# Attention heads written out and read in place, factors folded into scores, values and keys; input projection in blocks of 512 and 392 columns

**Profiler page.** The page is one execution under the profiler, slowest core; times in us unless marked ns, Lnnn a source line. Parts: engine busy times, 40 slices in busy tenths (PEclk is TensorE's granted clock), DMA queues, the critical chain, the costliest instruction groups (busy, mean ns, idle before and its releaser), DMA issues.

```text
span 2990.2 us, 36429 instructions
## 1 busy us (share of the span) xinstructions
PE 2947.8 (99%) x13441; PEld 2437.6 (82%) x13441; DVE 1762.4 (59%) x2204; ACT 1381.3 (46%) x1627; POOL 1.7 (0%) x10
## 2 busy tenths in 40 slices
PE   8999999999999999999999999999999999999999
PEld 7888777788888888888888887787888888888887
DVE  6577756576644554554575777656766554545454
ACT  4445554554444444444444455445544444444443
POOL 0000000000000000000000000000000000000000
PEclk9999999999999999999999999999999999999999
DMA  7656655575666666666666666556766666666655
GB/s 233 187 177 183 177 180 170 185 251 185 189 190 189 190 188 187 187 194 192 194 188 179 181 188 183 170 167 201 235 190 185 192 187 188 190 188 189 192 193 170
DMA packets 291250, 567.04 MB, mean 190 GB/s; under 512 B 18968, under 2 KB 61792, under 8 KB 291168
## 3 DMA queue, kind: packets, MB, share of 16 engines
q1 hardware_dynamic: 283872, 540.54, 60.5%
q10 hardware_dynamic: 7296, 25.44, 2.3%
HBM read 551.23 MB, written 14.68 MB: 189 GB/s over the span
## 4 chain that ended last, share of the span: by engine, by line
PE 94%; DVE 3%; ACT 1%; issue 1%; ACTq 0%; DVEq 0%; DMA 0%; PEld 0%; PEldq 0%
PE acc L368 60%; PE acc L373 30%; PE acc L391 1%; DVE small L1082 1%; PE acc L400 1%; DVE w_lo L1082 1%; PE acc L547 1%; PE acc L398 1%; ACT nat L708 0%; PE acc L406 0%; ACT w_hi L708 0%; PE acc L411 0%; DVE tmp L1082 0%; DVE arena L1082 0%; DVE nat L1082 0%
## 5 line engine op out<-in xcount | busy, mean ns | idle before, releaser
L1082 DVE TENSOR_TENSOR w_lo<-w_raw,w_hi 128x1024 fp32r<-128x1024 f32 x1024 | 1250.9, 1225 | 1138.3 <-ACT w_hi L708 1131.7
L708 ACT ACTIVATE w_hi<-w_raw 128x1024 fp32r<-128x1024 f32 x1024 | 1085.0, 1060 | 1536.2 <-PE acc L373 1522.0
L368 PE MATMUL acc<-w_hi,opa_hi 128*128 128x512 f32 (+1 forms) x2368 | 941.7, 398 | 1.8 <-DVE opa_lo L1153 1.8
L368 PE MATMUL acc<-w_hi,opa_lo 128*128 128x512 f32 (+1 forms) x2368 | 923.6, 390 | 0.0
L368 PE MATMUL acc<-w_hi,opb_hi 128*128 128x512 f32 x1728 | 676.9, 392 | 0.0
L368 PE MATMUL acc<-w_hi,opb_lo 128*128 128x512 f32 x1728 | 674.2, 390 | 0.0
L373 PE MATMUL acc<-w_lo,opa_hi 128*128 128x512 f32 (+1 forms) x2368 | 633.4, 389 | 0.0
L368 PEld LDWEIGHTS acc<-w_hi,opa_hi 128*128 128x128 f32 x2368 | 446.3, 188 | 96.4 <-issue 7.7
L373 PEld LDWEIGHTS acc<-w_lo,opa_hi 128*128 128x128 f32 x2368 | 444.7, 188 | 92.6 <-DVE w_lo L1082 0.2
L368 PEld LDWEIGHTS acc<-w_hi,opa_lo 128*128 128x128 f32 x2368 | 446.4, 189 | 88.3
L373 PE MATMUL acc<-w_lo,opb_hi 128*128 128x512 f32 x1728 | 462.3, 389 | 0.0
(11 more groups left out here) (144 smaller groups left out, 1013.4 us busy)
## 6 DMA issues: line engine op xcount, KB each, us to landing
w_raw<-in_w_gate_up_dram SPq DMA_DIRECT2D x352, 512.0 KB, 3.6
w_raw<-in_w_in_dram SPq DMA_DIRECT2D x192, 512.0 KB, 3.6
w_raw<-in_w_down_dram SPq DMA_DIRECT2D x176, 512.0 KB, 4.6
w_raw<-in_w_in_dram SPq DMA_DIRECT2D x160, 500.0 KB, 3.7
w_raw<-in_w_branch_dram SPq DMA_DIRECT2D x64, 512.0 KB, 4.9
w_raw<-in_w_out_dram SPq DMA_DIRECT2D x64, 512.0 KB, 4.3
gate_store<-nat ACTq DMA_DIRECT2D x24, 512.0 KB, 4.6
arena<-gate_store ACTq DMA_DIRECT2D x24, 512.0 KB, 5.4
```

The lines of the kernel that those rows point to most:

```text
L368: pe.matmul(bank(pair, t, width), op[j][:, kt + k, t * P:(t + 1) * P], w_hi[:, s, k, 0:width], start=(first and k == 0 and j == 0), stop=F ...
L708: return act.activation(out, in_, ACT.Copy, scale=scale)
L1082: return dve.tensor_tensor(out, a, b, op)
```

**Old kernel.**

- time, median of 3 runs: 2988.26 us (2986.01 to 2994.48)
- the profiled execution's own time: 2991.95 us
- span of the profiled execution: 2990.2 us
- TensorE (PE) busy: 2947.8 us, 99%
- TensorE weight load (PEld) busy: 2437.6 us, 82%
- VectorE (DVE) busy: 1762.4 us, 59%
- ScalarE (ACT) busy: 1381.3 us, 46%
- mean granted TensorE clock: 0.997
- chain that ended last: PE 94%, DVE 3%, ACT 1%, issue 1%

**Computes.**

```python
h = _rmsnorm(x, attn_norm[l])
(a_q, a_k, a_v, b_q, b_k, b_v, i_q, i_k, i_w, c_q, c_kv, c_kr, gates) = _split_cols(h @ w_in, IN_WIDTHS)
...
aq = _rope(_rmsnorm(a_q.reshape(bsz, seq, 2 * A_HEADS, A_QK_DIM), a_q_norm), a_rot)   # 4 heads, 2 maps of 64
a_o = _diff_attention(aq[..., 0, :], aq[..., 1, :], ak[..., 0, :], ak[..., 1, :], av, lam)
a_o = (_rmsnorm(a_o, a_sub_norm) * (1.0 - lam_init)).reshape(bsz, seq, A_OUT)
...
b_o = _dsa_attention(bq, bk, b_v, iq, ik, iw).reshape(bsz, seq, B_OUT)   # 4 heads of 128, keys chosen by 8 index heads
...
cq = _rope(_rmsnorm(c_q.reshape(bsz, seq, C_HEADS, C_QK_DIM), c_q_norm), C_ROPE_DIM)   # 8 heads, 64 + 128
kv = (_rmsnorm(c_kv, c_kv_norm) @ w_kv_b).reshape(bsz, seq, C_HEADS, C_NOPE_DIM + C_V_DIM)
k_nope, c_v = kv[..., :C_NOPE_DIM], kv[..., C_NOPE_DIM:]
k_rope = jnp.broadcast_to(c_kr[:, :, None, :], (bsz, seq, C_HEADS, C_ROPE_DIM))
ck = _rope(_rmsnorm(jnp.concatenate([k_rope, k_nope], axis=-1), c_k_norm), C_ROPE_DIM)
c_o = _dense_attention(cq, ck, c_v, C_QK_DIM ** -0.5).reshape(bsz, seq, C_OUT)
...
merged = g[:, :, 0] * (a_o @ w_a) + g[:, :, 1] * (b_o @ w_b) + g[:, :, 2] * (c_o @ w_c)
x = x + merged @ w_out
h = _rmsnorm(x, ffn_norm[l])
gate, up = jnp.split(h @ w_gate_up[l], 2, axis=-1)
x = x + (jax.nn.silu(gate) * up) @ w_down[l]
```

**Patch.**

- The first ten blocks of the input projection are nine of 512 columns and one of 392, in place of ten of 500.
- The loops over A and C heads of TensorE, ScalarE and VectorE are written out.
- The copies of A's, B's and the index heads' rows to `small` go: TensorE transposes them from `proj`. The index keys and `bk` are transposed once a layer, not four times.
- For C, the query's norm factor goes into the scores (per row), the value's norm factor into the transposed probabilities (per key), and the query's gain into the key's gain. The rotated parts of the queries are computed inside the A heads, those of the keys once per four heads. A C head has 4 transposes, and 4 more for every two heads, in place of 8. The keys are scaled in place (`stage_k`), one head ahead.
- The C keys' factors are computed in two halves. The output norm of A is done head by head inside the C heads, not after them.

```diff
-PC = GATES // 10
 PROJ1, PROJ2 = 6, 4
+STUB = GATES - (PROJ1 + PROJ2 - 1) * N
...
+        qk_n, qk_r = part(0, 512), part(512, 512)
+        iq_t, bq_t, ik_t = part(1024, SEQ), part(1280, SEQ), part(1536, SEQ)
+        ik_rows = part(1792, NT * P).rearrange("p (t n) -> p t n", t=NT)
+        rope_q = part(2048, 2 * NT * C_ROPE).rearrange("p (f t n) -> p f t n", f=2, t=NT)
+        qr_all = proj[:, :, IQ:IQ + C_HEADS * C_ROPE]
+        kr_all = proj[:, :, AK:AK + C_HEADS * C_ROPE]
...
-                    unit(units(l, 0), m, win, l, m, 0, PC)
+                    unit(units(l, 0), m, win, l, m, 0, N)
...
-                        unit(n, m, win, l, m, (PROJ1 + PROJ2 - 1) * PC - c * PC, PC)
+                        unit(n, m, win, l, m, (PROJ1 + PROJ2 - 1 - c) * N, N if c else STUB)
...
-            pool.memset(raw[:, :, :, PC:N], 0.0).then_inc(pool_const, 1)
...
                         def pair_t():
-                            pe.wait_ge(i_staged, h + (e + 1))
                             if last:
                                 pe.wait_ge(ckv_lo, l + 1)
+                            if h + e == l * PROJ2:
+                                pe.wait_ge(i_staged, l + 1)
+                                for t in range(NT):
+                                    pe.transpose(acc[:, 4, SEQ + t * P:SEQ + (t + 1) * P], ik_rows[:, t], ident[:, :])
+                                    pe.transpose(acc[:, 5, t * P:(t + 1) * P], proj[:, t, BK:BK + P], ident[:, :])
+                            at = IQ + (i * 2 + e) * P
                             for t in range(NT):
-                                pe.transpose(acc[:, 4, t * P:(t + 1) * P], bq_rows[:, t], ident[:, :])
-                                pe.transpose(acc[:, 4, SEQ + t * P:SEQ + (t + 1) * P], ik_rows[:, t], ident[:, :])
-                                mm = pe.transpose(acc[:, 5, t * P:(t + 1) * P], proj[:, t, BK:BK + P], ident[:, :])
+                                mm = pe.transpose(acc[:, 4, t * P:(t + 1) * P], proj[:, t, at:at + P], ident[:, :])
                             mm.then_inc(i_t, 1)
...
                         def a_t():
-                            pe.wait_ge(A["staged"], h + (e + 1))
-                            for m in range(2):
+                            pe.wait_ge(A["staged"], l + 1)
+                            for m, at in enumerate((AQ, AK)):
                                 for t in range(NT):
                                     mm = pe.transpose(acc[:, 4, m * SEQ + t * P:m * SEQ + (t + 1) * P],
-                                                      qk_rows[:, m, t], ident[:, :])
+                                                      proj[:, t, at + (i * 2 + e) * P:at + (i * 2 + e + 1) * P],
+                                                      ident[:, :])
...
-                with pe.Fori(0, C_HEADS // 2) as i:
-                    n = pe.snap(units(l, B_C) + i * (2 * UB))
-                    g = pe.snap(l * ACT_GROUPS + G_C + i * 2)
-                    h = pe.snap(l * C_HEADS + i * 2)
-                    hb = pe.snap(l * B_HEADS + i)
+                for i in range(C_HEADS // 2):
+                    n = units(l, B_C + i * 2)
+                    g = l * ACT_GROUPS + G_C + i * 2
+                    h = l * C_HEADS + i * 2
...
                         def c_t():
                             pe.wait_ge(C["staged"], h + (e + 1))
-                            if e == 1:
-                                pe.wait_ge(B["p_ready"], hb + 1)
-                            half = C_QK // 2
-                            for b, rows in ((4, q_rows), (5, k_rows)):
-                                for j in range(2):
-                                    for t in range(NT):
-                                        mm = pe.transpose(acc[0:half, b, j * SEQ + t * P:j * SEQ + (t + 1) * P],
-                                                          rows[:, t, j * half:(j + 1) * half], ident[:, :])
+                            for t in range(NT):
+                                cq = CQ + hc * C_QK + C_ROPE
+                                if e == 0:
+                                    pe.transpose(acc[:, 5, t * P:(t + 1) * P], qr_all[:, t, i * P:(i + 1) * P], ident[:, :])
+                                    pe.transpose(acc[:, 5, SEQ + t * P:SEQ + (t + 1) * P],
+                                                 kr_all[:, t, i * P:(i + 1) * P], ident[:, :])
+                                pe.transpose(acc[:, 4, t * P:(t + 1) * P], proj[:, t, cq:cq + C_NOPE], ident[:, :])
+                                mm = pe.transpose(acc[:, 4, SEQ + t * P:SEQ + (t + 1) * P], kv[:, t, hc, 0:C_NOPE],
+                                                  ident[:, :])
                             mm.then_inc(C["qk_t"], 1)
 
                         def c_scores():
                             pe.wait_ge(C["qk_sb"], h + (e + 1))
-                            half = C_QK // 2
-                            scores(acc[:, 6, 0:KEYS], [q_t[0:half, j * SEQ:(j + 1) * SEQ] for j in range(2)],
-                                   [k_t[0:half, j * SEQ:(j + 1) * SEQ] for j in range(2)], C["scored"])
+                            r = slice(C_ROPE * e, C_ROPE * (e + 1))
+                            scores(acc[:, 6, 0:KEYS], [qk_n[:, 0:SEQ], qk_r[r, 0:SEQ]],
+                                   [qk_n[:, SEQ:2 * SEQ], qk_r[r, SEQ:2 * SEQ]], C["scored"])
 
                         def c_p_t():
                             pe.wait_ge(C["p_ready"], h + (e + 1))
...
-                            out_t(7, v_rows, p_t[:, 0], C["o_done"])
+                            out_t(7, kv[:, :, hc, C_NOPE:], p_t[:, 0], C["o_done"])
...
                         def b_t():
-                            pe.wait_ge(B["staged"], hb + 1)
+                            at = BQ + i * B_DIM
                             for t in range(NT):
-                                mm = pe.transpose(acc[:, 5, t * P:(t + 1) * P], bq_rows[:, t], ident[:, :])
+                                mm = pe.transpose(acc[:, 5, t * P:(t + 1) * P], proj[:, t, at:at + B_DIM], ident[:, :])
                             mm.then_inc(B["qk_t"], 1)
...
                         def b_p_t():
+                            pe.wait_ge(B["p_ready"], hb + 1)
...
                         def c_qk_sb(n):
                             act.wait_ge(C["qk_t"], h + (e + 1))
-                            half = C_QK // 2
-                            copy(q_t[0:half, :], acc[0:half, 4, :])
-                            copy(k_t[0:half, :], acc[0:half, 5, :]).then_inc(C["qk_sb"], 1)
+                            if e == 0:
+                                copy(qk_r, acc[:, 5, :])
+                            copy(qk_n, acc[:, 4, :]).then_inc(C["qk_sb"], 1)
...
-                            copy(p_t[:, 0], acc[:, 4, 0:KEYS]).then_inc(C["p_sb"], 1)
+                            if h + e == l * C_HEADS:
+                                act.wait_ge(rs_ready, l * 3 + 2)
+                            copy(p_t[:, 0, 0:SEQ], acc[:, 4, 0:SEQ], r_kv[:, 0:1])
+                            copy(p_t[:, 0, SEQ:KEYS], acc[:, 4, SEQ:KEYS], r_kv[:, 1:2]).then_inc(C["p_sb"], 1)
...
+                def latent_tables():
+
+                    half, at = C_ROPE // 2, ROPE_AT["c"]
+                    cc, ss = rope_sb[:, :, at:at + C_ROPE], rope_sb[:, :, at + C_ROPE:at + 2 * C_ROPE]
+
+                    def g(a, n):
+                        return gains[:, GCQ + a:GCQ + a + n].unsqueeze(1).to_broadcast([P, NT, n])
+                    step(tt(rope_q[:, 0], cc, g(0, C_ROPE), ALU.mult), False)
+                    step(tt(rope_q[:, 1, :, 0:half], ss[:, :, 0:half], g(half, half), ALU.mult), False)
+                    step(tt(rope_q[:, 1, :, half:], ss[:, :, half:], g(0, half), ALU.mult), False)
+                    nope = slice(GCK + C_ROPE, GCK + C_QK)
+                    step(tt(gains[:, nope], gains[:, nope], gains[:, GCQ + C_ROPE:GCQ + C_QK], ALU.mult))
 
...
-                    def stage_a():
-                        wait(A["o_out"], h + 1)
-                        for m, at in enumerate((AQ, AK)):
-                            step(dve.tensor_copy(qk_rows[:, m], proj[:, :, ds(at + i * P, P)]), False)
-                        dve.tensor_copy(v_rows, proj[:, :, ds(AV + i * P, P)]).then_inc(A["staged"], 1)
...
+                    def q_rope():
+                        half, at = C_ROPE // 2, CQ + i * (2 * C_QK)
+                        X = heads(proj[:, :, at:at + 2 * C_QK], 2)
+                        ta = tmp[:, 0:2 * P].rearrange("p (t h d) -> p t h d", t=NT, h=2)
+                        tb = tmp[:, 512:512 + 2 * P].rearrange("p (t h d) -> p t h d", t=NT, h=2)
+                        cc, ss = rope_q[:, 0], rope_q[:, 1]
+                        step(tt(ta, X[:, :, :, 0:C_ROPE], over(cc, 2), ALU.mult), False)
+                        step(tt(tb[:, :, :, 0:half], X[:, :, :, half:C_ROPE], over(ss[:, :, 0:half], 2), ALU.mult), False)
```

(145 more changed lines are left out.)

144 lines of the change are left out of this document (55 added, 89 removed).

**After the run.** Faster: a run takes 1.3% less time than it did.

| | before | after |
|---|---|---|
| time, median | 2988.32 us (2986.01 to 2994.48, 4 runs) | 2953.05 us (2951.29 to 2954.05, 4 runs) |
| span of the profiled execution | 2990.2 us | 2950.7 us |
| TensorE busy | 2947.8 us | 2936.3 us |
| VectorE busy | 1762.4 us | 1731.3 us |
| mean granted TensorE clock | 0.997 | 1.000 |

The ratio is 0.987, with a 95% interval of 0.9855 to 0.9884: about 35 us faster.

A forecast was written before the change was run, and what follows sets the result against it. PE was taken to bound the kernel everywhere, so only its instructions and stops count. Stops 28.4 - 3, clock 4, transposes 7 and blocks 3 sum to 39 us: 2988 - 39 = 2949 us, range 2935 to 2968.

The forecast's parts named there:

- staged rows behind a softmax: Second head of each C pair: PE waits for staged rows behind a softmax, 15.4 us over eight waits.
- Stops: PE's stops at C pairs' second heads, C stage start and before the branches: 28.4 us, all but 3 us removed.
- The slow clock behind the stops: After stops PE runs slowly, eight matmuls taking 3.31 us instead of 1.81; 4 us back over both layers.
- Transposes, 56 fewer: A layer has 16 fewer for C and 12 fewer for index heads; at 0.13 us each, 7 us saved.
- The narrow block: 392-column blocks: 192 matmuls save 10 us if proportional to columns, nothing if another floor sets the price; 3 us taken.
- The written-out loops: No gain term; only PE's instructions and stops count, and written-out programs appear only in the way to slower.
- The forecast way to a slower kernel: Written-out programs and VectorE work in A and KV blocks delay halves: 2 us in each of 24 blocks, 2997 us; slower 0.03.

**Why the prediction was right, and which of its terms were not.**

Forecast were 2949 us (2935 to 2968) and 0.94 for faster. Measured were 2953.05 us against 2988.32, ratio 0.987 (0.9855 to 0.9884).

**Main cause.** TensorE sets the time, and it stopped for VectorE at fixed places around the C heads: eight times before the second head of a pair (15.4 us in all), twice at the start of the C stage (6.0), twice before A's output transposes (5.1). All twelve are gone after, and with them the five stretches of half clock that followed some of them. The stages that held them gained 11.9 + 9.3 + 8.9 = 30.1 us between the two traces, although the C heads' scores became 12.3 us dearer. Each kind was tried alone:

- In the kernel before, moving only the B head's softmax division ahead of the staging removed the eight stops and took 2992.7 us to 2971.65 (ratio 0.9926). They came from order together with work: the transposes waited for that softmax, which stood behind 3.4 us of staging and two weight units on VectorE. The prediction had this wait as one for staged rows behind a softmax; it was the softmax itself. The changed kernel cures it in two ways. Its softmax still stands behind two weight units, but the staging ahead of it is gone, and the second head's transposes write only PSUM bank 4 and no longer wait for it. In its trace the division ends at 444.34 us, 0.5 us after the transposes have started, so with the wait kept a shorter stop would be left (lines below). How the 15.4 us divide between the lighter staging and the moved wait was not tried.
- In the changed kernel, putting the C keys' factors back to their late place brought back 0.5 us a layer of the 3.0, 2954.2 us in all. The lighter staging removed most of that stop, and the earlier factors at most the last 0.5.
- In the kernel before, leaving out A's output norm shortened each branch stage from 95.8 to 91.3 us, the length it has in the changed kernel, though the whole gained only 4.3 us.

The softmax division and the first of the second head's transposes in the kernel after (start, us, what):

```profile
443.78 0.55 DVE L1186 TENSOR_SCALAR small<-small,rsum 128x128 f32<-128x128 f32 x2
443.82 0.27 PE L555 MATMUL acc<-ident,arena 128*128 128x128 f32 x1
```

**Stops, forecast to give back 25.4 of 28.4 us: right**, if slightly low; all of it came back. The 28.4, read from idle time in windows, is the three kinds (26.5) and two waits of 0.8 us that the prediction did not name, for ScalarE at the first B head's scores. They are gone too:

```profile
PE acc L398 <- ACT tmp L708: 1.6, 2, 0.8
```

**The slow clock behind the stops, forecast 4 us: mis-sized.** The forecast went by one place, eight matmuls in 3.31 us in place of 1.81, and a mean clock of 0.99 over 29 us. Behind the stop before the branches, the kernel before ran at the lower of the two clock levels, 1.2 GHz. Windows of its layer 0, the stop, the stretch behind it, and what follows:

```profile
591.00:594.19 3.19, 0.86 (x8) 0.86 (x9) 2.90 (x3) 2.12 (x2) 0.00 (x0) 1.00 0.56 221
594.19:597.60 3.41, 3.41 (x11) 2.73 (x9) 2.67 (x3) 2.08 (x3) 0.00 (x0) 0.50 0.50 136
597.60:600.00 2.40, 2.40 (x12) 1.92 (x11) 0.03 (x1) 1.06 (x1) 0.00 (x0) 1.00 0.98 342
```

The granted clock is 0.50 in the middle one. The branch stages gained 8.9 us where the stops account for 5.1, so this place alone gave 3.8. Three more such stretches lay in the C stage (a pair with one took 55.84 us, one without 54.27), five in all, and none is left: 8.3 us, worked out from TensorE's 16.5 us of work in them. The whole ledger bears this out. What stops, blocks, transposes and scores don't explain is about 11 us: 39.6 + 1.7 (program start) - 28.4 - 8.7 - 5.3 (transposes: 1.8 in the index blocks, 3.5 in C) + 12.3 = 11.2. Of these about 8.3 are clock, 1.9 are transposes that cost 1.05 to 1.08 us behind each of ten stops and 0.87 in flow, and 0.7 is in the A heads. With the stops gone the runs lie within 2.8 us of each other, where those of the kernel before lay within 8.5.

**Transposes, 56 fewer, forecast 7 us: nearly right.** In steady flow one costs 0.11 us (eight in 0.87), so the 24 of the index heads cost 2.6 us and the 32 of C 3.5, 6.1 in all; the three index blocks that changed in little else gave 1.8. The forecast 0.13 us for one was read behind a stop, where eight took 1.08 us.

**The narrow block, forecast 3 us as a guess between 0 and 10: mis-sized.** A 500-column unit costs the same 2.72 us as a 512-column one, so nine widened blocks cost nothing. The 392-column block fell from 23.48 to 19.13 us in each layer, 45 ns for each of its 96 matmuls, 8.7 us in all. That is close to the proportional 53 ns: at 392 columns the price nearly follows the columns.

**Not in the prediction: the scores of C.** It counted transposes and took the score matmuls as unchanged, since their number and columns are. But 96 + 96 rows had become 128 + 64. Contracting the rotary part over all 128 rows took 2953.05 us to 2940.52; keeping 64 rows but grouping the matmuls, two changes of row count a head in place of four, took it to 2946.51. So each change between 128-row and 64-row operands costs about 0.19 us, 64 of them 12.3 us, a third of the gain. The Trainium skill, TensorEngine Tiling (Array Packing), section Tiling Modes, says that changing the tiling mode drains TensorE. The traces fit, with 0.19 us for one change and weight loads that stand idle for 0.33 us at it; that a drain is what takes the time, none of them shows. The section gives no duration, but with its statement in mind this term could have been foreseen. A row of the kernel before showed the price too: behind the A heads' scores, contracted over 64 rows, eight weight matmuls took 2.04 us in place of 1.84.

**The written-out loops, priced at nothing: wrong.** TensorE shows no gap at its own loop turns, but the other engines gain. Writing the loops out in the kernel before, and nothing else, gave 2977.71 us against 2992.7. VectorE's instructions in the staging followed each other sooner (0.03 in place of 0.28 us at one place, 0.37 us in all before a stop), ScalarE's work ahead of them was sooner too, and each of the eight stops was 0.6 us shorter. Four of the five stretches of half clock were gone as well. This gain overlaps with that of the moved softmax, since both shorten the same stops, and the two don't add up. In the changed kernel those stops and the half clock are gone, so the loops' share is inside these two terms.

That the total came within 4 us is luck, because the errors cancelled: the clock gave 4 us more than forecast, the narrow block 6, the stops 3 and the transposes behind them 2, and the scores took 12.

The forecast way to a slower kernel, VectorE's added work in the A and key/value blocks delaying the weight halves, did not happen. The key/value block takes 43.52 us in both traces, and the A blocks are 0.66 us shorter.

**What to carry to other kernels.**

Where one engine sets the time, look for its stops first and follow the chain behind the stop on the engine that it waits for: here one moved line on VectorE, tried alone, was worth 21 us, and the whole rewrite 35. Half clock behind the stops comes on top of the stops themselves, here 8.3 us on 28.4. When row counts of matmul operands are changed, count the changes between 64-row and 128-row operands in the order of issue, and group them. A loop can cost not only at its turn but also between the instructions inside it, on whichever engine the critical one waits for (0.37 us of VectorE's staging here).

**What the runs showed of the hardware that was not expected.**

- Changing between 128-row and 64-row operands costs TensorE about 0.19 us each way (0.41 in place of 0.22 us for two matmuls on the way in, 2.04 in place of 1.84 for eight on the way back); operands of 96 rows go with those of 128 at no price (0.45 + 0.87 us for eight score matmuls at 96 rows, 0.44 + 0.87 at 128).
- With weights of 128 rows by 512, 500 and 392 columns, a matmul took 0.227, 0.227 and 0.181 us (a whole block's 96 matmuls: 23.48 us at 500 columns, 19.13 at 392, with 1.7 us of other work in each). Twelve columns fewer than 512 gave nothing, 120 fewer gave most of their share. Where between the two the price starts to fall was not tried.
- The half clock came behind some stops and not behind others of the same length: five stretches of 3.4 us for twelve stops. Behind a stop of 1.97 us at 452 us the clock stayed at 1.00. Behind one of 1.94 us at 507 us it was 0.50 from 508.85 to 512.26, and the eight transposes took 1.70 us in place of 1.05 and the eight matmuls 2.81 in place of 1.85:

```profile
508.60 1.70 PE acc L547 x8
510.29 2.81 PE acc L368 x8
```
